# Expert weights in single transfers of 16 KB per partition, TensorE's loop over experts 8 to 27, and a reordered final expert

## The chip, the cores and the metric

The kernel runs on one core of a Trainium2 chip (trn2). The time is the device time of one execution in microseconds. A core has five engines with queues of their own: TensorE (PE; its weight loads are listed as PEld), VectorE (DVE), ScalarE (ACT), GpSimd (POOL) and SyncE (SP). Here SP issues all transfers but one. They run on 16 DMA engines, and each engine takes the rows of 8 of the 128 partitions. The engines meet at semaphores only.

## The reference

One layer of a decoder trunk for 256 tokens of width 1024: two token mixers in parallel, then 32 experts of which each token takes four.

```python
h = h + merged @ w_out                              # conv and attention mixers before it
hn = rmsnorm(h, norm_ffn_g)
logits = hn @ router_w + router_b
top_val, top_idx = lax.top_k(logits, TOP_K)         # 4 of 32
top_w = softmax(top_val)
# per expert e, for the tokens that chose it
gu = xb @ w_gate_up[e] + b_gate_up[e]               # 1024 x 2048, float32
gate = minimum(gu[:, :D_FF], 7.0)
up = clip(gu[:, D_FF:], -7.0, 7.0)
act = (up + 1.0) * (gate * sigmoid(1.702 * gate))
y = act @ w_down[e] + b_down[e]                     # 1024 x 1024, float32
out = rmsnorm_final(h + sum of y * top_w)
```

All weights are float32. An expert's are 8 MiB for gate and up and 4 MiB for down, 12 MiB in all; the 32 experts' are 384 MiB.

## The kernel before

**Stages.** The mixers take the first 290 us or so. Then the experts run one after the other. Each gathers up to 64 tokens into 64 slots by a product with a one-hot matrix (`gather`, L947), turns them over (`flip_gathered`, L976), multiplies with the gate and up weights (L1005), takes the clipped and gated product on DVE and ACT, turns it over (L1046), multiplies with the down weights (L1058), and adds the result to the tokens' sums in PSUM by a product with a 0/1 matrix (`scatter`, L981 and L983). The result is split in a high part `y_hi` (ACT) and the rest `y_lo` (DVE, L1597), so a scatter is two matmuls. The scatter of an expert is issued in the next one, ahead of its L1046; that of the last expert stands in `finish`.

**Units and buffers.** An expert's weights come in 6 units of 2 MiB, 16 KB per partition: four of gate and up (u = 0 to 3), two of down (u = 4 and 5). They lie in 11 buffers for the first 22 units, and after that in turn in 10. SP issues the transfer of a unit as soon as TensorE has counted the unit used that lay in its buffer (`unit_used`; `unit_ahead` says which that is). TensorE waits for the unit's own semaphore (`buffer_in`), in `wait_expert_unit`. In the last expert, units 3 and 5 come in two halves (`in_parts`, L587 and L588).

**Pairs.** In the experts 10 to 29 (`PAIRED_EXPERTS`) two neighbouring units come in one transfer, `load_pair` (L600): 4 MiB, 32 KB per partition, once both buffers are free. It signals the first unit's semaphore alone, and TensorE doesn't wait for the second. Elsewhere `load_expert_unit` (L590) brings one unit.

**Order of the work.** Every engine's order is written out by hand. On SP, DVE and ACT all 32 experts are unrolled. On TensorE experts 0 to 9 are unrolled, 10 to 29 run in a hardware loop of four rounds of five experts (`expert_passes`, `LOOP_FROM`, `LOOP_TO`, `PERIOD` = 5), and 30 and 31 are unrolled.

**An expert on DVE** (`body`): clip the gate (L1576), multiply it by the sigmoid that ACT made (L1579), wait for the up sums and clip them (L1581), `(up + 1) * gate` (L1585), then the weights of the slots and the 0/1 matrix (L1590, L1591), and two pieces of `y_lo` (L1597), one for each half of the columns.

**Finish.** TensorE scatters the last expert's two halves; ACT squares each sum (L1301), DVE multiplies by the gain (L1606), then root, reciprocal, scaling and the store.

Of the kernel before, what the change touches and what calls it, by code (L numbers as in the profile page):

```python
# [26 lines left out]
ALU = mybir.AluOpType  # L27
# [13 lines left out]
SWIGLU_LIMIT = 7.0  # L41
# [5 lines left out]
TT = SEQ // P  # L47
# [83 lines left out]
GU_UNITS = 4  # L131
DOWN_UNITS = 2
EXPERT_UNITS = GU_UNITS + DOWN_UNITS
# [4 lines left out]
FEWER_BUFFERS_FROM = 2 * BUFFERS  # L138
LAST_FIRST = (EXPERTS - 1) * EXPERT_UNITS
PERIOD = math.lcm(EXPERT_UNITS, TURN) // EXPERT_UNITS  # L140
LOOP_FROM = 2 * PERIOD
LOOP_TO = LOOP_FROM + (EXPERTS - 1 - LOOP_FROM) // PERIOD * PERIOD
PAIRED_EXPERTS = range(LOOP_FROM, LOOP_TO)


def buffer_place(i):

    return i % BUFFERS if i < FEWER_BUFFERS_FROM else (i - FEWER_BUFFERS_FROM) % TURN
# [7 lines left out]
def leads_pair(i):  # L156

    return i % 2 == 0 and i // EXPERT_UNITS in PAIRED_EXPERTS


def signals(i):

    return sum(buffer_place(j) == buffer_place(i) and not (j % 2 and leads_pair(j - 1)) for j in range(i + 1))
# [41 lines left out]
def build(nc, x, table, norm_mix_g, w_in, conv_w, w_conv_out, w_attn_out, w_out, norm_ffn_g, router_w,  # L205
          router_b, w_gate_up, b_gate_up, w_down, b_down, norm_final_g, out):
    with ExitStack() as ctx:
# [3 lines left out]
        def sem(name):  # L211
            return ctx.enter_context(nc.semaphore(name))
# [4 lines left out]
        def at(name, offset, shape, dt=F32):  # L217
            return nc.alloc_sbuf_tensor_at(name, shape, dt, offset=offset)
# [45 lines left out]
        y_hi = at("y_hi", from_a + 4 * 4 * HALF, [P, 2, HALF], F32R)  # L264
        y_lo = at("y_lo", from_a + 4 * 6 * HALF, [P, 2, HALF], F32R)
# [3 lines left out]
        scat_sb = at("scat_sb", where[0], [P, TT, P], F32R)  # L269
# [41 lines left out]
        def part(area, at, n):  # L311
            return area[:, at:at + n]

        gate_sb = part(area_a, 0, HALF)
        up_sb = part(area_a, HALF, HALF)
# [15 lines left out]
        ps = ctx.enter_context(nc.psum_tensor("ps", [P, 8, HALF], F32))  # L331


        GATE, UP, Y0, Y1 = 0, 1, 2, 3
# [18 lines left out]
        unit_used = sem("unit_used")  # L353
# [58 lines left out]
        up_ready = sem("up_ready")  # L412
# [10 lines left out]
        scattered = sem("scattered")  # L423
# [18 lines left out]
        def place(it, u, turn=None):  # L442

            if isinstance(it, int) and it < EXPERTS:
                i = it * EXPERT_UNITS + u
                return buffer_place(i), signals(i)
            if turn is not None:  # L450
                i = (LOOP_FROM + turn[1]) * EXPERT_UNITS + u
                return buffer_place(i), turn[0] * (PERIOD * EXPERT_UNITS // TURN) + signals(i)
            i = LAST_FIRST + u
            return buffer_place(i), it + (signals(i) + 1 - EXPERTS)
# [4 lines left out]
        def gathers(r, e):  # L459

            return e + 1 if isinstance(r, int) else r * (EXPERTS + 1) + e

        def is_last(it):
            return isinstance(it, int) and it == EXPERTS - 1
# [4 lines left out]

        def wait_expert_unit(eng, it, u, turn=None):  # L470

            if u % 2 and (turn is not None or isinstance(it, int) and leads_pair(it * EXPERT_UNITS + u - 1)):
                return
            at, loads = place(it, u, turn)
            eng.wait_ge(buffer_in[at], loads * 16)
# [14 lines left out]
        def expert_passes(eng, start, body, finish, end=None, loop=False):  # L490
# [3 lines left out]
            if loop:  # L494
                for e in range(LOOP_FROM):
                    body(0, e)
                with eng.Fori(0, (LOOP_TO - LOOP_FROM) // PERIOD) as j:
                    for c in range(PERIOD):
                        body(0, j * PERIOD + (LOOP_FROM + c), (j, c))
                for e in range(LOOP_TO, EXPERTS):  # L500
# [219 lines left out]
        def _(pe):  # L720
# [185 lines left out]
            for t in range(TT):  # L906
# [7 lines left out]
                      start=True, stop=False)  # L914
            pe.matmul(ps[:, COUNTS, EXPERTS:TT * EXPERTS], tb("ones"), chosen[:, 0, :],
                      start=False, stop=True).then_inc(routed, 1)

            for t in range(TT):
                mm = pe.matmul(ps[:, MOST, 0:EXPERTS], tb("ones"), chosen[:, t, :],
                               start=(t == 0), stop=(t == TT - 1))  # L920
# [57 lines left out]
                mm.then_inc(xg_flipped, 1)  # L978

            def scatter(t, n):  # L980
                pe.matmul(ps[:, 4 + 2 * t + n, :], scat_sb[:, t, :], y_hi[:, n, :],  # L981
                          start=False, stop=False, skip_group_check=True)
                return pe.matmul(ps[:, 4 + 2 * t + n, :], scat_sb[:, t, :], y_lo[:, n, :],  # L983
                                 start=False, stop=True, skip_group_check=True)

            def start(r):
                g = gathers(r, 0)
# [110 lines left out]
            def finish(r):  # L1098

                pe.wait_ge(scat_ready, (r + 1) * EXPERTS)  # L1100
                for n in range(2):
                    pe.wait_ge(y_hi_ready, r * (2 * EXPERTS) + (2 * EXPERTS - 1 + n))
                    pe.wait_ge(y_lo_ready, r * (2 * EXPERTS) + (2 * EXPERTS - 1 + n))
                    for t in range(TT):
                        scatter(t, n).then_inc(scattered, 1)

            expert_passes(pe, start, body, finish, loop=True)


# [206 lines left out]
        def _(dve):  # L1316
# [223 lines left out]
            def pick_bias(e):  # L1540
                for h in range(2):
                    column = tab[:, bass.ds(e + (TABLE["fold"][0] + h * EXPERTS), 1)]
                    last = dve.tensor_copy(pick[:, h, :], column.to_broadcast([P, SLOTS]))
                last.then_inc(pick_ready, 1)

            def start(r):
                if not isinstance(r, int):
                    dve.wait_ge(gathered, gathers(r, 0) - 1)
                    dve.wait_ge(stored, r * (2 * TT * 16))
                    dve.wait_ge(scattered, r * (2 * TT))  # L1550
                    dve.memset(scat_sb[:].bitcast(F32), 0.0)
                    dve.tensor_scalar(slot_of[:], slot_of[:], -float(SLOTS), None, ALU.add).then_inc(route_step, 1)
                    dve.wait_ge(route_step, r + ROUTE_STEPS)
                next_tokens(0)
                if isinstance(r, int):
                    count_most()
                    dve.wait_ge(logit_step, 1)
                pick_bias(0)
                if isinstance(r, int):
                    weigh()  # L1560

            def body(r, e):
                it = r * EXPERTS + e
                g = gathers(r, e)
                used = it * EXPERT_UNITS + N_MIX
                dve.wait_ge(gathered, g)
                if not is_last(it):
                    next_tokens(e + 1)
                if not (isinstance(it, int) and it == 0):
                    dve.wait_ge(scat_flipped, it)  # L1570
                for t in range(TT):
                    last = dve.tensor_scalar(whot[:, t, :], tb("slot"), slot_of[:, t, bass.ds(e, 1)],
                                             weight[:, t, bass.ds(e, 1)], ALU.is_equal, ALU.mult)
                last.then_inc(whot_ready, 1)
                dve.wait_ge(gate_summed, it + 1)
                dve.tensor_scalar(gate_sb, ps[:, GATE, :], SWIGLU_LIMIT, None, ALU.min).then_inc(gate_ready, 1)  # L1576
                dve.wait_ge(gate_ready, it + 1)
                dve.wait_ge(sig_ready, it + 1)
                dve.tensor_tensor(gate_sb, gate_sb, sig_sb, ALU.mult).then_inc(gated, 1)  # L1579
                dve.wait_ge(unit_used, used + GU_UNITS)  # L1580
                dve.tensor_scalar(up_sb, ps[:, UP, :], SWIGLU_LIMIT, -SWIGLU_LIMIT, ALU.min, ALU.max).then_inc(  # L1581
                    up_ready, 1)
                dve.wait_ge(gated, it + 1)
                dve.wait_ge(up_ready, it + 1)
                dve.scalar_tensor_tensor(out=act_sb, in0=up_sb, scalar=1.0, in1=gate_sb, op0=ALU.add,  # L1585
                                         op1=ALU.mult).then_inc(act_ready, 1)
                if not is_last(it):
                    pick_bias(e + 1)
                dve.wait_ge(scat_flipped, it + 1)
                dve.tensor_reduce(w_slot[:], ps[:, SCAT_T, 0:SEQ], AX_X, ALU.add).then_inc(slot_weighed, 1)  # L1590
                dve.tensor_scalar(scat_sb[:], ps[:, SCAT_T, 0:SEQ].rearrange("p (t s) -> p t s", t=TT), 0.0, None,  # L1591
                                  ALU.is_gt).then_inc(scat_ready, 1)
                for n in range(2):
                    if n == 1:
                        dve.wait_ge(unit_used, used + EXPERT_UNITS)
                    dve.wait_ge(y_hi_ready, it * 2 + (n + 1))
                    dve.scalar_tensor_tensor(out=y_lo[:, n, :], in0=ps[:, Y0 + n, :], scalar=w_slot[:, 0:1],  # L1597
                                             in1=y_hi[:, n, :].bitcast(F32), op0=ALU.mult,
                                             op1=ALU.subtract).then_inc(y_lo_ready, 1)
# [62 lines left out]
```

## Time and profile before

| | |
|---|---|
| median of 3 runs | 1207.99 us (1207.15 to 1208.13) |
| the profiled execution | 1207.33 us |
| its span, first to last instruction | 1205.4 us |
| PE busy | 1171.5 us, 97% |
| DVE, ACT, POOL busy | 355.3, 285.9, 154.8 us |
| moved by DMA | 453.98 MB, mean 377 GB/s |
| granted TensorE clock | 0.998 |

The span is cut into 40 slices of 30.1 us; the mixers fill the first ten. A busy PE is not PE at its peak, since matmuls are pipelined. What an engine waited for, and the chain of work that ended last, say more than its share. For a transfer the trace gives the start of its issue on SP and the time from there to its landing, which is when the last of the 16 DMA engines has signalled.

### The profile page before, as it was taken

What the parts mean: (1) busy time and instruction counts of PE and PEld (TensorE: products, weight loads), DVE (VectorE), ACT (ScalarE), POOL (GpSimd) and SP (SyncE); (2) the same over time, 40 slices, a digit from 0 to 9 for tenths busy, and PEclk for the clock granted to TensorE, in tenths of its full rate; (3) what the DMA queues carried; (4) which work ended last, traced back from release to release, by engine and by line L of the source; (5) the groups of instructions that cost most, each with busy time, mean ns of one, the idle gap of its engine ahead of it and who ended that gap; (6) DMA issues with size and microseconds to landing.
All of it is one profiled execution on the core that took longest, in us unless ns stands there. A gap on an engine that the chain in (4) does not pass through costs nothing.

```text
span 1205.4 us, 14670 instructions
## 1 busy us (share of the span) xinstructions
PE 1171.5 (97%) x6292; PEld 595.0 (49%) x6292; DVE 355.3 (29%) x706; ACT 285.9 (24%) x454; POOL 154.8 (13%) x60
## 2 busy tenths in 40 slices
PE   9999999999999999999999999999999999999996
PEld 8988888786333334433333333334333333333332
DVE  5647932353222222222222222222222222222212
ACT  6855544533111111111111111111111111111112
POOL 4552266763000000000000000000000000000000
PEclk9999999999999999999999999999999999999999
DMA  9965346778999999999999999999999999999995
GB/s 324 303 193 160 112 149 229 277 293 337 427 429 426 427 429 427 428 428 433 431 431 433 424 435 433 432 432 430 431 434 430 434 434 427 434 431 433 425 425 217
DMA packets 57170, 453.98 MB, mean 377 GB/s; under 512 B 5664, under 2 KB 26272, under 8 KB 39968
## 3 DMA queue, kind: packets, MB, share of 16 engines
q1 hardware_dynamic: 56976, 453.02, 91.4%
q8 instruction: 35, 0.57, 0.2%
q10 hardware_dynamic: 144, 0.26, 0.1%
q14 instruction: 15, 0.12, 0.0%
HBM read 452.22 MB, written 1.05 MB: 376 GB/s over the span
## 4 chain that ended last, share of the span: by engine, by line
PE 75%; DMA 17%; DVE 4%; ACT 2%; POOL 1%; issue 1%; SPq 0%; DVEq 0%; ACTq 0%
PE ps L1005 28%; DMA weights<-in_w_gate_up 16%; PE ps L1058 16%; PE ps L817 9%; PE ps L794 8%; PE ps L947 3%; PE ps L981 2%; PE ps L966 2%; PE ps L983 2%; PE ps L976 2%; PE ps L1046 1%; POOL w_lo L688 1%; DVE w_lo L1331 1%; ACT area_a L1285 1%; DMA h_tok<-in_x 0%
## 5 line engine op out<-in xcount | busy, mean ns | idle before, releaser
L1005 PE MATMUL ps<-weights,area_a 128*64 128x512 f32 x2048 | 459.4, 596 | 8.6 <-DMA weights<-in_w_gate_up 8.6
L1005 PEld LDWEIGHTS ps<-weights,area_a 128*64 128x64 f32 x2048 | 142.9, 137 | 281.9 <-issue 261.0
L1058 PE MATMUL ps<-weights,area_a 128*64 128x512 f32 x1024 | 226.8, 595 | 8.7 <-ACT area_a L1285 5.5
L1576 DVE TENSOR_SCALAR area_a<-ps 128x512 f32<-128x512 f32 x32 | 22.1, 692 | 437.3 <-PE ps L1005 437.3
L1058 PEld LDWEIGHTS ps<-weights,area_a 128*64 128x64 f32 x1024 | 75.8, 137 | 139.1 <-issue 130.8
L688 POOL TENSOR_TENSOR w_lo<-ring,w_hi 128x1024 fp32r<-128x1024 f32 x38 | 119.0, 3132 | 113.9 <-ACT w_hi L1126 102.5
L1597 DVE SCALAR_TENSOR_TENSOR y_lo<-ps,small,y_hi 128x512 fp32r<-128x512 f32 x64 | 48.0, 751 | 212.7 <-ACT y_hi L1290 182.7
L794 PE MATMUL ps<-a_hi,w_hi 128*128 128x256 f32 x320 | 91.8, 287 | 0.8 <-POOL w_lo L688 0.8
L794 PE MATMUL ps<-a_lo,w_hi 128*128 128x256 f32 x320 | 90.5, 283 | 0.0
L794 PE MATMUL ps<-a_hi,w_lo 128*128 128x256 f32 x320 | 90.4, 283 | 0.0
L1126 ACT CAST w_hi<-ring 128x2048 fp32r<-128x2048 f32 x37 | 70.6, 1909 | 75.2 <-PE ps L817 39.2
L1274 ACT COPY area_a<-ps 128x512 f32<-128x512 f32 x31 | 18.1, 585 | 280.2 <-PE ps L947 280.2
L1331 DVE TENSOR_TENSOR w_lo<-ring,w_hi 128x1024 fp32r<-128x1024 f32 x37 | 52.3, 1414 | 65.5 <-ACT w_hi L1126 65.4
L1276 ACT ACTIVATE area_a<-area_a 128x512 f32<-128x512 f32 x32 | 20.1, 629 | 210.9 <-DVE area_a L1576 210.9
L794 PEld LDWEIGHTS ps<-a_hi,w_hi 128*128 128x128 f32 x320 | 61.3, 191 | 2.7 <-issue 1.7
L1290 ACT ACTIVATE y_hi<-ps,small 128x512 fp32r<-128x512 f32 x32 | 22.0, 687 | 170.1 <-PE ps L1058 170.1
L794 PEld LDWEIGHTS ps<-a_lo,w_hi 128*128 128x128 f32 x320 | 61.3, 192 | 0.0
L794 PEld LDWEIGHTS ps<-a_hi,w_lo 128*128 128x128 f32 x320 | 61.3, 192 | 0.0
L947 PE MATMUL ps<-n_tok,tab 128*64 128x512 f32 x256 | 60.6, 592 | 0.0
L981 PE MATMUL ps<-y_hi,scat_sb 128*128 128x512 f32 x128 | 53.9, 421 | 0.9 <-ACT y_hi L1292 0.9
L983 PE MATMUL ps<-y_lo,scat_sb 128*128 128x512 f32 x128 | 50.6, 395 | 0.0
L817 PE MATMUL ps<-w_hi,a_hi 128*128 128x512 f32 x128 | 50.0, 391 | 0.2 <-DVE w_lo L1331 0.2
(167 smaller groups left out, 1033.8 us busy)
## 6 DMA issues: line engine op xcount, KB each, us to landing
weights<-in_w_gate_up SPq DMA_DIRECT2D x40, 4096.0 KB, 33.8
weights<-in_w_gate_up SPq DMA_DIRECT2D x47, 2048.0 KB, 12.8
weights<-in_w_down SPq DMA_DIRECT2D x20, 4096.0 KB, 35.2
weights<-in_w_down SPq DMA_DIRECT2D x23, 2048.0 KB, 14.0
ring<-in_w_in SPq DMA_DIRECT2D x31, 1024.0 KB, 6.5
ring<-in_w_conv_out SPq DMA_DIRECT2D x4, 1024.0 KB, 5.0
ring<-in_w_attn_out SPq DMA_DIRECT2D x2, 1024.0 KB, 7.2
ring_n<-in_w_out SPq DMA_DIRECT2D x2, 1024.0 KB, 6.2
```

What stands on the lines that cost most here:

```text
L688: pool.tensor_tensor(w_lo[n % AHEAD][:, UNIT // 2:], ring[slot_of_unit(n)][:, UNIT // 2:], w_hi[n % AHEAD][:, UNIT // 2:].bitcast(F32), AL ...
L794: mm = pe.matmul(ps[:, bank, m * COLS:(m + 1) * COLS], w_parts[wp][:, k, m * P:(m + 1) * P], x_parts[xp][:, k, :], start=(k + m + wp + xp ...
L817: mm = pe.matmul(ps[:, bank, :], x_parts[xp][:, KH * half + k, t * P:(t + 1) * P], w_parts[wp][:, k, :], start=(half + k + xp + wp == 0), ...
L947: mm = pe.matmul(ps[n * SLOTS:(n + 1) * SLOTS, XG, :], onehot[:, t, :], n_tok[:, t, n * HALF:(n + 1) * HALF], start=(t == 0), stop=(t == T ...
L966: pe.matmul(ps[h * SLOTS:(h + 1) * SLOTS, GATE + b, q * COLS:(q + 1) * COLS], pick[rows, q, :], b_gu[rows, :].rearrange("p (a h c) -> p h ...
L981: pe.matmul(ps[:, 4 + 2 * t + n, :], scat_sb[:, t, :], y_hi[:, n, :], start=False, stop=False, skip_group_check=True)
L983: return pe.matmul(ps[:, 4 + 2 * t + n, :], scat_sb[:, t, :], y_lo[:, n, :], start=False, stop=True, skip_group_check=True)
L1005: mm = pe.matmul(ps[h * SLOTS:(h + 1) * SLOTS, GATE + b, :], xg_t[:, 2 * (u % 2) + r2, (u // 2) * SLOTS:(u // 2 + 1) * SLOTS], cols[:, h], ...
L1058: return pe.matmul(ps[h * SLOTS:(h + 1) * SLOTS, Y0 + n, :], act_t[:, r2, v * SLOTS:(v + 1) * SLOTS], buffer_of(it, GU_UNITS + v, turn)[:, ...
L1126: act.copy(w_hi[n % AHEAD][:], ring[slot_of_unit(n)][:]).then_inc(hi_done, 1)
L1331: dve.tensor_tensor(w_lo[n % AHEAD][:, 0:UNIT // 2], ring[slot_of_unit(n)][:, 0:UNIT // 2], w_hi[n % AHEAD][:, 0:UNIT // 2].bitcast(F32), ...
L1597: dve.scalar_tensor_tensor(out=y_lo[:, n, :], in0=ps[:, Y0 + n, :], scalar=w_slot[:, 0:1], in1=y_hi[:, n, :].bitcast(F32), op0=ALU.mult, o ...
```

## The change

No pairs are left: `PAIRED_EXPERTS` is empty, so all units of all experts come by `load_expert_unit`, and TensorE waits for each. The loop on TensorE begins at expert 8 and ends before 28; experts 28 to 31 are unrolled behind it. In the last expert alone, DVE clips the up sums ahead of the multiplication by the sigmoid (`clip_up`). In `finish`, TensorE issues the two `y_hi` matmuls of a half ahead of its wait for `y_lo`.

```diff
-LOOP_FROM = 2 * PERIOD
+LOOP_FROM = 8
 LOOP_TO = LOOP_FROM + (EXPERTS - 1 - LOOP_FROM) // PERIOD * PERIOD
-PAIRED_EXPERTS = range(LOOP_FROM, LOOP_TO)
+PAIRED_EXPERTS = ()
...
         def wait_expert_unit(eng, it, u, turn=None):
 
-            if u % 2 and (turn is not None or isinstance(it, int) and leads_pair(it * EXPERT_UNITS + u - 1)):
+            if u % 2 and (isinstance(it, int) and leads_pair(it * EXPERT_UNITS + u - 1)):
                 return
...
             def scatter(t, n):
-                pe.matmul(ps[:, 4 + 2 * t + n, :], scat_sb[:, t, :], y_hi[:, n, :],
-                          start=False, stop=False, skip_group_check=True)
-                return pe.matmul(ps[:, 4 + 2 * t + n, :], scat_sb[:, t, :], y_lo[:, n, :],
-                                 start=False, stop=True, skip_group_check=True)
+                scatter_part(t, n, y_hi, False)
+                return scatter_part(t, n, y_lo, True)
+
+            def scatter_part(t, n, y, ends):
+                return pe.matmul(ps[:, 4 + 2 * t + n, :], scat_sb[:, t, :], y[:, n, :],
+                                 start=False, stop=ends, skip_group_check=True)
...
                 for n in range(2):
                     pe.wait_ge(y_hi_ready, r * (2 * EXPERTS) + (2 * EXPERTS - 1 + n))
+                    for t in range(TT):
+                        scatter_part(t, n, y_hi, False)
                     pe.wait_ge(y_lo_ready, r * (2 * EXPERTS) + (2 * EXPERTS - 1 + n))
                     for t in range(TT):
-                        scatter(t, n).then_inc(scattered, 1)
+                        scatter_part(t, n, y_lo, True).then_inc(scattered, 1)
...
+            def clip_up(it, used):
+                dve.wait_ge(unit_used, used + GU_UNITS)
+                dve.tensor_scalar(up_sb, ps[:, UP, :], SWIGLU_LIMIT, -SWIGLU_LIMIT, ALU.min, ALU.max).then_inc(
+                    up_ready, 1)
...
                 dve.tensor_scalar(gate_sb, ps[:, GATE, :], SWIGLU_LIMIT, None, ALU.min).then_inc(gate_ready, 1)
+                if is_last(it):
+                    clip_up(it, used)
                 dve.wait_ge(gate_ready, it + 1)
                 dve.wait_ge(sig_ready, it + 1)
                 dve.tensor_tensor(gate_sb, gate_sb, sig_sb, ALU.mult).then_inc(gated, 1)
-                dve.wait_ge(unit_used, used + GU_UNITS)
-                dve.tensor_scalar(up_sb, ps[:, UP, :], SWIGLU_LIMIT, -SWIGLU_LIMIT, ALU.min, ALU.max).then_inc(
-                    up_ready, 1)
+                if not is_last(it):
+                    clip_up(it, used)
```

SP's queue from expert 8 to expert 11, before:

```order
L590 DMA weights<-in_w_gate_up 128x4096 [waits unit_used] x4
L590 DMA weights<-in_w_down 128x4096 [waits unit_used] x2
L590 DMA weights<-in_w_gate_up 128x4096 [waits unit_used] x4
L590 DMA weights<-in_w_down 128x4096 [waits unit_used] x2
L600 DMA weights<-in_w_gate_up 128x8192 [waits unit_used] x2
L600 DMA weights<-in_w_down 128x8192 [waits unit_used]
L600 DMA weights<-in_w_gate_up 128x8192 [waits unit_used] x2
L600 DMA weights<-in_w_down 128x8192 [waits unit_used]
```

and after the change:

```order
L590 DMA weights<-in_w_gate_up 128x4096 [waits unit_used] x4
L590 DMA weights<-in_w_down 128x4096 [waits unit_used] x2
L590 DMA weights<-in_w_gate_up 128x4096 [waits unit_used] x4
L590 DMA weights<-in_w_down 128x4096 [waits unit_used] x2
L590 DMA weights<-in_w_gate_up 128x4096 [waits unit_used] x4
L590 DMA weights<-in_w_down 128x4096 [waits unit_used] x2
L590 DMA weights<-in_w_gate_up 128x4096 [waits unit_used] x4
L590 DMA weights<-in_w_down 128x4096 [waits unit_used] x2
```

From expert 10 to expert 29 an expert's three transfers of 4 MiB have become six of 2 MiB; nothing else moves on SP.

DVE in the last expert, before:

```order
L1576 TENSOR_SCALAR area_a<-ps 128x512 [waits gate_summed]
L1579 TENSOR_TENSOR area_a<-area_a 128x512 [waits sig_ready,gate_ready]
L1581 TENSOR_SCALAR area_a<-ps 128x512 [waits unit_used]
L1585 SCALAR_TENSOR_TENSOR area_a<-area_a 128x512 [waits up_ready,gated]
L1590 TENSOR_REDUCE small<-ps 128x1 [waits scat_flipped]
```

and after, where L1585, L1552, L1590 and L1595 are the same four steps in the order clip gate, clip up, multiply, combine:

```order
L1585 TENSOR_SCALAR area_a<-ps 128x512 [waits gate_summed]
L1552 TENSOR_SCALAR area_a<-ps 128x512 [waits unit_used]
L1590 TENSOR_TENSOR area_a<-area_a 128x512 [waits sig_ready,gate_ready]
L1595 SCALAR_TENSOR_TENSOR area_a<-area_a 128x512 [waits up_ready,gated]
L1600 TENSOR_REDUCE small<-ps 128x1 [waits scat_flipped]
```

The clip of the up sums has moved from behind the wait for the sigmoid to ahead of it.

PE's scatters in `finish`, before:

```order
L981 MATMUL ps<-y_hi,scat_sb 128x512 [waits y_lo_ready,y_hi_ready,scat_ready]
L983 MATMUL ps<-y_lo,scat_sb 128x512
L981 MATMUL ps<-y_hi,scat_sb 128x512
L983 MATMUL ps<-y_lo,scat_sb 128x512
L981 MATMUL ps<-y_hi,scat_sb 128x512 [waits y_lo_ready,y_hi_ready]
```

and after:

```order
L985 MATMUL ps<-y_hi,scat_sb 128x512 [waits y_hi_ready,scat_ready]
L985 MATMUL ps<-y_hi,scat_sb 128x512
L985 MATMUL ps<-y_lo,scat_sb 128x512 [waits y_lo_ready]
L985 MATMUL ps<-y_lo,scat_sb 128x512
L985 MATMUL ps<-y_hi,scat_sb 128x512 [waits y_hi_ready]
```

The wait for `y_lo` now stands behind the two `y_hi` matmuls of each half.

## Rows read from the trace of the kernel before

**Rows 1.** The page: busy tenths of the DMA engines in 40 slices of the span.

```profile
DMA  9965346778999999999999999999999999999995
```

**Rows 2.** Busy time by stretch (singles, pairs, singles); last columns clock, DMA share, GB/s.

```profile
310.00:530.00 220.00, 216.82 (x1097) 85.47 (x1098) 48.82 (x112) 30.57 (x56) 0.00 (x0) 1.00 1.01 427
560.00:1080.00 520.00, 509.01 (x2546) 195.78 (x2546) 113.69 (x261) 71.33 (x131) 0.00 (x0) 1.00 1.00 431
1130.00:1180.00 50.00, 48.88 (x250) 18.50 (x250) 9.64 (x23) 5.84 (x11) 0.00 (x0) 1.00 1.00 426
```

**Rows 3.** What PE waited for, 300 to 900 us: total, times, longest.

```profile
PE ps L1058 <- ACT area_a L1285: 3.1, 12, 0.3
```

**Rows 4.** The same view, 900 to 1130 us.

```profile
PE ps L1005 <- DMA weights<-in_w_gate_up: 8.1, 14, 0.9
```

**Rows 5.** The same view, 1130 to 1200 us.

```profile
PE ps L1005 <- DMA weights<-in_w_gate_up: 0.6, 1, 0.6
```

**Rows 6.** The chain that ended last: start us, us, what.

```profile
622.33 7.09 PE ps L1058 x32
...
650.04 7.09 PE ps L1058 x32
...
906.68 38.51 DMA weights<-in_w_gate_up
...
963.51 39.96 DMA weights<-in_w_gate_up
...
1022.07 40.37 DMA weights<-in_w_gate_up
...
1080.67 40.04 DMA weights<-in_w_gate_up
...
1135.53 39.74 DMA weights<-in_w_gate_up
```

**Rows 7.** A single unit's transfer in the early stretch: issue start, time to landing.

```profile
L590 SPq DMA_DIRECT2D weights<-in_w_down x1: 328/328/328, 328.9 to 328.9; - x1
...
DMA to landing us min/median/max: 11.0/11.0/11.0
```

**Rows 8.** The same view, 36 transfers later.

```profile
L590 SPq DMA_DIRECT2D weights<-in_w_down x1: 327/327/327, 498.8 to 498.8; - x1
...
DMA to landing us min/median/max: 17.3/17.3/17.3
```

**Rows 9.** Timeline of the end, all engines: start us, us, what, idle before it.

```profile
1181.59 0.69 DVE L1576 TENSOR_SCALAR area_a<-ps 128x512 f32<-128x512 f32 x1 [12.83 <-PE ps L1005]
...
1183.05 0.69 DVE L1579 TENSOR_TENSOR area_a<-area_a 128x512 f32<-128x512 f32 x1 [0.77 <-ACT area_a L1276]
...
1183.65 0.69 DVE L1581 TENSOR_SCALAR area_a<-ps 128x512 f32<-128x512 f32 x1
...
1184.07 0.40 PE L983 MATMUL ps<-y_lo,scat_sb 128*128 128x512 f32 x1
...
1184.45 0.69 DVE L1585 SCALAR_TENSOR_TENSOR area_a<-area_a 128x512 f32<-128x512 f32 x1
1185.20 0.75 PE L1046 MATMUL ps<-tab,area_a 128*128 128x128 f32 x4 [0.73 <-DVE area_a L1585]
...
1193.52 1.62 DVE L1597 SCALAR_TENSOR_TENSOR y_lo<-ps,small,y_hi 128x512 fp32r<-128x512 f32 x2 [6.56 <-ACT y_hi L1290]
...
1194.42 0.47 PE L981 MATMUL ps<-y_hi,scat_sb 128*128 128x512 f32 x1 [0.87 <-ACT y_hi L1292]
...
1195.16 0.58 ACT L1301 ACTIVATE ps<-ps 128x512 f32<-128x512 f32 x1 [0.87 <-PE ps L983]
```

**Rows 10.** The transfer of unit 4 of the last expert: issue start, time to landing.

```profile
L590 SPq DMA_DIRECT2D weights<-in_w_down x1: 2285/2285/2285, 1143.6 to 1143.6; - x1
...
DMA to landing us min/median/max: 41.6/41.6/41.6
```

**Rows 11.** Timeline of SP's last weight issue: start us, us of the issue.

```profile
1150.19 4.24 SPq L588 DMA_DIRECT2D weights<-in_w_down  x1
```

## Prediction
> **What bounds the kernel now.** The first view to read is the DMA line of the page [rows 1]. From the eleventh of the 40 slices on, some 300 us after the start, it shows 9 in every slice but the last: all 16 engines always have a packet. The table by stretch says the same in numbers [rows 2]: a share of 1.00 to 1.01, and 427 GB/s, 431 GB/s and 426 GB/s. The middle stretch is the one with pairs.
>
> PE looks full too, so the second view is what PE waited for. From 300 to 900 us no transfer is in its list; the longest wait is 0.3 us on ACT [rows 3]. PE needs 27.71 us for an expert (L1058 starts at 622.33 and 650.04 [rows 6]). But 12 MiB at 431 GB/s take 29.2 us. PE is faster than the transfers, and until 900 us it lives on units that landed ahead. Then the store is empty: from 900 to 1130 us it waits 14 times for gate and up weights [rows 4], and the chain that ended last goes through the transfers [rows 6]. In the last stretch there is one more such wait, of 0.6 us, and it ends at 1135.53 + 39.74 = 1175.27 [rows 5, 6]. From there a fixed tail of 30.1 us runs to the span's end at 1205.4. So **the end is the 1175.27 of the transfers plus the tail**, and the change touches both.
>
> **Part 1: 60 pairs become 120 singles.** 20 experts times 3. The bytes are the same, so only the time per byte counts. Landings are the exact measure.
>
> - Pairs: the chain's transfer waits end at 906.68 + 38.51 = 945.19, at 1003.47, 1062.44 and 1120.72 [rows 6], and each is two experts, six pairs, from the next. Two of the gaps are 58.28, or 9.713 us for a pair. The middle one is 58.97, longer by 0.7: a stray step.
> - Singles: unit 5 of one expert lands at 328.9 + 11.0 = 339.9 [rows 7], unit 5 of the sixth expert after it, 36 transfers later, at 498.8 + 17.3 = 516.1 [rows 8]. That is 4.894 us each, 9.789 for two.
>
> The difference is 0.076 us per pair, **60 times 0.076 = +4.6 us**, all of it on the path, because the 16 engines have no gap to hide it in. The rates of the table give nearly that: 251.7 MB take 584.0 us at 431 GB/s and 589.4 us at 427, +5.4 [rows 2]. I take 4.6, since landings carry no missing records and the rates are rounded.
>
> The nearest rows bound this term. Low: one stray step on the slowest DMA engine fewer than before; the two nearest are worth 0.7 (above) and some 0.7 in the last stretch (below), together 1.4, so +3.2. High: in the last stretch one pair and nine singles land between 1120.72 and 1175.27 [rows 6]. Less 9.71 for the pair that leaves 44.84, or 4.98 each, 0.09 more than the early ones. I don't take it for all, since one stray step of 0.7 in nine explains nearly all of it; it is the price of a rival below.
>
> Against this stands a rule of the Trainium skill, DMA: Bandwidth & Descriptors, section "Why small descriptors are slow (HBM only)": about three cycles of overhead for each packet, on a fabric of 850 MHz. Each engine gets 8 more packets for each pair split, 480 in all; by that rule they cost an estimated 1.7 us, and the sum would end at about 1208.7 rather than 1211.6. Rows 2 and 6 to 8 show nearly three times as much, and I follow the rows.
>
> **Part 2: SP.** It issues 60 more transfers, a third of a microsecond each in the usual case. Its last one took 4.24 us [rows 11], since the queue was full. SP has nothing else to do before the store, and a full queue is a busy one: nothing. If the queue were to run dry instead, each late issue would show as a lower DMA share.
>
> **Part 3: PE.** It waits for each unit rather than for each second one, and its loop covers experts 8 to 27, still four rounds of five; twelve experts stand outside it, as before. Any extra issue time is covered by the 27.71 us that PE needs against the 29.4 us (6 times 4.894) in which the transfers now bring an expert. If the cover were gone, each 0.1 us on an expert would count about 32 times; there are 1.6 us to spare.
> A unit that used to wait for its neighbour can be used 4.9 us sooner, and its buffer is given back sooner. In a stretch bound by the transfers that gains nothing: the queue is full already. At the end it gains nothing either, because the last two experts were singles before too, and PE was waiting at 1175.27.
>
> **Part 4: the final expert on DVE** [rows 9]. DVE clips the gate from 1181.59 to 1182.28, then waits 0.77 us for ACT's sigmoid, multiplies at 1183.05, clips up at 1183.65 and combines at 1184.45. The up sums are complete some 0.4 us after the gate's (two pairs of matmuls), so the clip can run from 1182.3 to 1183.0, inside that wait. The combining step follows the multiplication at about 1183.8 rather than 1184.45: **-0.65 us**. PE's last scatter ends at 1184.47, so L1046 can start at 1184.55 instead of 1185.20. L1058 then wants unit 4 at about 1185.8; it landed at 1143.6 + 41.6 = 1185.2 [rows 10], 0.6 us before. That cover is thin, but it stands. If unit 4 came late, up to all of this gain would go.
>
> **Part 5: the last scatter** [rows 9]. The two pieces of `y_lo` take 1.62 us from 1193.52, so the first is done at 1194.3. PE's first `y_hi` matmul starts at 1194.42, and ACT's first square at 1195.16. The first `y_hi` is ready by 1193.5, as DVE starts on it then. So with the new order both `y_hi` matmuls run before 1194.3, and the first `y_lo` matmul starts at 1194.4, where the `y_hi` did. The square begins one matmul step sooner, at 1194.85: **-0.3 us**. ACT's four squares run back to back, so this reaches the end. Bounds for parts 4 and 5 together: -0.6 if unit 4 eats half of part 4, -1.1 if every handover shortens.
>
> **The sum.** +4.6 - 0.65 - 0.3 = +3.65 us on the profiled execution's 1207.33, which is 1211.0. The median of the three runs lies 0.66 above that execution: 1207.99 + 3.65 = **1211.6 us**, 0.3% slower. A measurement of this kernel tells about 0.2% (2.4 us) from no change. The terms' bounds give 1210.1 (3.2 - 1.1) to, by the rates, 1212.8 (5.4 - 0.6).
>
> **The rivals.**
>
> - **The size of a transfer costs nothing.** The two rates would differ for another reason, such as what else runs in those stretches; this is also the case in which only the price by the page's rule is paid. Parts 4 and 5 remain: 1207.0 us. Against it: the rate goes 427, 431, 426 and thus falls again as soon as the pairs are over [rows 2].
> - **The full queue costs more.** With singles SP runs into a full queue not for a few issues but from the time PE's store is empty, about 907 us. For: in the only stretch where singles met a full queue they landed 4.98 us apart, not 4.89. About 44 units land from 907 to 1121, which makes 44 times 0.09 = 3.9 us on top: 1215.5. Against: the stray step.
> - **PE, not the transfers, sets the end: the faster side.** With pairs, PE sat at 1120.72 until both units of a pair were there, and ran from then on with one pause of 0.6 us in 54.6 us [rows 5, 6]. If the transfers were ahead of PE in the last two experts, the coarse wait would be what ends last, and singles would give back up to one unit, 4.9 us: 1207.99 - 4.9 - 0.95 = 1202.1. It decides from the point at which the wait at 1175.27 is nil. Against: it isn't nil, and later landings make it larger.
>
> **How the numbers follow.** The forecast has 0.77, the full queue 0.09, the free size 0.09, the faster side 0.05. Slower by over 0.2% means above 1210.4: the full queue, and the forecast but for its low end (0.06), 0.80. Within 0.2%: the free size and that low end, 0.15. Faster: 0.05. The range is 1209.6 to 1215.5: it holds the forecast with its bounds and half a microsecond of scatter below, and reaches to the full queue; the free size and the faster side are left out, 0.14.
>
> **What would show it.** Right: 431 GB/s is gone from the page's middle, all full slices show 425 to 429, a DMA share of 1.01; the last transfer wait of the chain ends near 1180; in the final expert the up clip lies between gate clip and multiplication; the tail behind that last wait is 29.2 us instead of 30.1. SP's issues grow to about 4 us from about 900 us on. Wrong: landings of singles closer than 4.85 or wider than 4.95 us, a last transfer wait of PE that is gone, a DMA share below 1.00, PE taking over 29 us for an expert before 900 us, or L1058 of the last expert waiting for a transfer.

## The result, and the profile after

The median is 1211.36 us over 7 runs (1211.16 to 1211.59), against 1207.99 us over 7 of the kernel before (1207.15 to 1208.48): a ratio of 1.003, with a 95% interval of 1.002 to 1.004. The kernel is slower by 0.3%, which is small but clear of the scatter. The profiled execution took 1211.3 us, with a span of 1209.5 us. The forecast was 1211.6.

The page's DMA line reads as before [rows 1]. The table by stretch of the changed kernel (columns as in rows 2):

```profile
310.00:530.00 220.00, 216.81 (x1098) 85.69 (x1098) 48.79 (x112) 30.65 (x56) 0.00 (x0) 1.00 1.01 428
560.00:1080.00 520.00, 509.18 (x2550) 194.37 (x2550) 113.43 (x260) 71.52 (x131) 0.00 (x0) 1.00 1.01 428
1130.00:1180.00 50.00, 45.41 (x231) 17.69 (x229) 10.23 (x24) 5.87 (x12) 0.00 (x0) 1.00 1.00 426
```

The middle stretch has fallen from 431 to 428 GB/s, the rate of the stretch ahead of it, with a share of 1.01 where it was 1.00 [rows 2]. The engines are as busy as before and move less, so the packets themselves take longer per byte.

The transfer waits in the chain that ended last, and beside them PE's own list of waits:

```profile
907.25 41.61 DMA weights<-in_w_gate_up
...
962.91 44.62 DMA weights<-in_w_gate_up
...
1021.87 45.10 DMA weights<-in_w_gate_up
...
1080.95 44.74 DMA weights<-in_w_gate_up
...
1136.27 44.01 DMA weights<-in_w_gate_up
```

```profile
PE ps L1007 <- DMA weights<-in_w_gate_up: 12.6, 17, 1.9
```

The waits end at 948.86, 1007.53, 1066.97, 1125.69 and 1180.28. The first and third gap are 58.67 and 58.72 for two experts, 4.89 us a unit; the kernel before had 58.28 [rows 6]. The second, 59.44, holds a stray step of 0.7 as before's second did. (A stray step is one landing that comes 0.7 to 1.5 us later behind the one ahead of it than all others do.) The last wait ends 5.01 us later than before's 1175.27. Behind it lie 29.2 us rather than 30.1. So 5.0 - 0.9 = 4.1 us more span, against 3.4 between the medians.

How much of the 5.0 belongs to the split pairs shows in the landing of the same two transfers on both sides of them: the last unit issued ahead of the first pair, and unit 5 of expert 29. The kernel before, each time the issue and its landing:

```profile
L590 SPq DMA_DIRECT2D weights<-in_w_down x1: 328/328/328, 526.6 to 526.6; - x1
...
DMA to landing us min/median/max: 20.4/20.4/20.4
...
L600 SPq DMA_DIRECT2D weights<-in_w_down x1: 328/328/328, 1089.1 to 1089.1; - x1
...
DMA to landing us min/median/max: 41.3/41.3/41.3
```

and the changed kernel:

```profile
L590 SPq DMA_DIRECT2D weights<-in_w_down x1: 328/328/328, 527.1 to 527.1; - x1
...
DMA to landing us min/median/max: 20.4/20.4/20.4
...
L590 SPq DMA_DIRECT2D weights<-in_w_down x1: 1116/1116/1116, 1090.3 to 1090.3; - x1
...
DMA to landing us min/median/max: 45.2/45.2/45.2
```

Before: 547.0 and 1130.4. After: 547.5 and 1135.5. The stretch has grown from 583.4 to 588.0, by **4.6 us**, which is the term. The other half microsecond was there before the first split pair (547.5 against 547.0).

The end of the changed kernel, DVE, PE and ACT (columns as in rows 9):

```profile
1186.60 0.69 DVE L1585 TENSOR_SCALAR area_a<-ps 128x512 f32<-128x512 f32 x1 [14.72 <-PE ps L1007]
...
1187.46 0.69 DVE L1552 TENSOR_SCALAR area_a<-ps 128x512 f32<-128x512 f32 x1 [0.17 <-PE ps L1007]
...
1188.07 0.69 DVE L1590 TENSOR_TENSOR area_a<-area_a 128x512 f32<-128x512 f32 x1
...
1188.79 0.69 DVE L1595 SCALAR_TENSOR_TENSOR area_a<-area_a 128x512 f32<-128x512 f32 x1
...
1190.80 7.09 PE L1060 MATMUL ps<-weights,area_a 128*64 128x512 f32 x32 [0.30 <-ACT area_a L1289]
...
1197.97 0.70 PE L985 MATMUL ps<-y_hi,scat_sb 128*128 128x512 f32 x2
1198.67 0.73 PE L985 MATMUL ps<-y_lo,scat_sb 128*128 128x512 f32 x2
1199.21 0.58 ACT L1305 ACTIVATE ps<-ps 128x512 f32<-128x512 f32 x1 [0.58 <-PE ps L985]
```

From the gate's clip to the combining step it is now 1188.79 - 1186.60 = 2.19 us; it was 1184.45 - 1181.59 = 2.86 [rows 9]. The up clip sits in the wait for the sigmoid, and DVE's multiplication shows no wait any more. Two `y_hi` matmuls run ahead of the first `y_lo`. From the combining step to ACT's first square it is 10.42 us, where it was 10.71. That makes 0.67 and 0.29 us.

### The profile page after: what moved, and what is told of

The parts are those of the page before. It is cut to its first block, busy times and chain, and to the rows that moved or that the text cites. A ratio compares the mean times of both kernels' runs of the same rounds, so it can differ in the third digit from the quotient of the medians.

```text
span 1209.5 us, 14729 instructions
## 1 busy us (share of the span) xinstructions
PE 1172.7 (97%) x6292; PEld 592.5 (49%) x6292; DVE 355.2 (29%) x706; ACT 286.5 (24%) x454; POOL 154.9 (13%) x60
## 4 chain that ended last, share of the span: by engine, by line
PE 73%; DMA 19%; DVE 4%; ACT 2%; POOL 1%; issue 1%; SPq 0%; DVEq 0%; ACTq 0%
PE ps L1007 27%; DMA weights<-in_w_gate_up 18%; PE ps L1060 16%; PE ps L817 9%; PE ps L794 7%; PE ps L985 4%; PE ps L947 3%; PE ps L966 2%; PE ps L1048 1%; PE ps L976 1%; POOL w_lo L688 1%; DVE w_lo L1335 1%; ACT area_a L1289 1%; DMA g_mix<-in_norm_mix_g 1%; DVE rows L1415 0%
## 5 line engine op out<-in xcount | busy, mean ns | idle before, releaser
L1007 PE MATMUL ps<-weights,area_a 128*64 128x512 f32 x2048 | 460.8, 596 | 12.7 <-DMA weights<-in_w_gate_up 12.6
L1060 PE MATMUL ps<-weights,area_a 128*64 128x512 f32 x1024 | 226.8, 595 | 8.7 <-ACT area_a L1289 5.5
L1585 DVE TENSOR_SCALAR area_a<-ps 128x512 f32<-128x512 f32 x32 | 22.1, 692 | 441.7 <-PE ps L1007 441.7
L1060 PEld LDWEIGHTS ps<-weights,area_a 128*64 128x64 f32 x1024 | 75.8, 137 | 139.1 <-issue 128.4
```

The costliest lines, as they stand in the source:

```text
L1007: mm = pe.matmul(ps[h * SLOTS:(h + 1) * SLOTS, GATE + b, :], xg_t[:, 2 * (u % 2) + r2, (u // 2) * SLOTS:(u // 2 + 1) * SLOTS], cols[:, h], ...
L1060: return pe.matmul(ps[h * SLOTS:(h + 1) * SLOTS, Y0 + n, :], act_t[:, r2, v * SLOTS:(v + 1) * SLOTS], buffer_of(it, GU_UNITS + v, turn)[:, ...
```

## The experiments

Four questions: is the sum additive, does the price hang on the transfer or on the packet, what are the stray steps between landings, and is there a better kernel. They ran in three batches, each with its own runs of the kernel before. Its median was 1207.43 us beside the first experiment, the two on pieces and the unrolled TensorE; 1207.51 beside the pairs undone alone, the pairs from expert 8 and both kernels with pairs from 4; and 1207.32 beside the other three. Differences "to before" are to the batch's own. The changed kernel's is +3.37 us, to a median of 1207.99; it wasn't run again, so what is compared with it carries some half a microsecond of doubt. The 95% interval of a distance to before is about 1.1 us to either side, and 1.7 where a kernel ran four or five times. Where the argument rests on less, the landings in the traces have to carry it.

### Both parts by themselves

The kernel before with the new final expert:

```diff
-LOOP_FROM = 8
+LOOP_FROM = 2 * PERIOD
...
-PAIRED_EXPERTS = ()
+PAIRED_EXPERTS = range(LOOP_FROM, LOOP_TO)
...
-            if u % 2 and (isinstance(it, int) and leads_pair(it * EXPERT_UNITS + u - 1)):
+            if u % 2 and (turn is not None or isinstance(it, int) and leads_pair(it * EXPERT_UNITS + u - 1)):
```

This diff is against the changed kernel, as are all that follow unless they say otherwise. The four kernels that begin their pairs at expert 4 or 6, and the one in pieces of 16 KB, build on this one, and their diffs show only what comes on top.

> The kernel before with the final expert and the last scatter as in the change: pairs in experts 10 to 29, loop 10 to 29. My theory (the change is the sum of a dearer transfer, +4.5 us, and a shorter tail, -0.95 us) gives 1207.0 us, 0.9 to 1.0 below before, the last transfer wait of the chain at 1175.3 again and 29.2 us behind it. Rival A (the tail's gain is real only because the transfers end later, and here unit 4 or the last scatter's inputs are late) gives 1207.6 to 1208.0. Rival B (the 0.58 us by which this execution's early stretch ran later belongs to the change) would show here as nothing, and the changed kernel would stay 4.4 us above this one.

Measured: 1206.37 us, -1.06 to before, ratio 0.9991 (0.9982 to 1.0). The interval just reaches 1, but of the 11 runs of this kernel none took over 1206.72 us, and of the 21 of the kernel before only one took less. The last transfer wait ends at 1135.92 + 39.57 = 1175.5, with 29.3 us behind it, where before had 30.1. The gain is there without later transfers (rival A is out).

The kernel before with its pairs undone, nothing else (diff against before):

```diff
-PAIRED_EXPERTS = range(LOOP_FROM, LOOP_TO)
+PAIRED_EXPERTS = ()
...
-            if u % 2 and (turn is not None or isinstance(it, int) and leads_pair(it * EXPERT_UNITS + u - 1)):
+            if u % 2 and (isinstance(it, int) and leads_pair(it * EXPERT_UNITS + u - 1)):
```

> The kernel before with its pairs undone and nothing else: loop 10 to 29, the old final expert. My theory: +4.5 us over before, 1211.9 where before is at 1207.4, 0.95 us over the changed kernel, with 30.1 us behind the last transfer wait. Rival (the loop's place is a part of the change's cost): less than 4.5 us over before.

Measured: 1212.10 us, +4.59 to before, ratio 1.0038 (1.0024 to 1.0052). The two parts sum to 4.59 - 1.06 = +3.53; the change as a whole is +3.37. In its trace DVE's final expert has the old distances, 1189.54 - 1186.67 = 2.87 us.

Pairs in the changed kernel's own loop:

```diff
-PAIRED_EXPERTS = ()
+PAIRED_EXPERTS = range(LOOP_FROM, LOOP_TO)
...
-            if u % 2 and (isinstance(it, int) and leads_pair(it * EXPERT_UNITS + u - 1)):
+            if u % 2 and (turn is not None or isinstance(it, int) and leads_pair(it * EXPERT_UNITS + u - 1)):
```

> The changed kernel with pairs in its loop's experts 8 to 27 (60 pairs again). It differs from pairs10_tail only in where the loop and the pairs lie. My theory (the loop's place costs nothing) gives the time of pairs10_tail, 1.0 us below before, within 0.4 us. Rival (the loop's place is part of what the change costs, as four experts stand behind it and two did) gives up to 0.5 us more than pairs10_tail.

Measured: 1206.58 us, -0.93 to before: as with the loop over 10 to 29. The loop's place costs nothing that can be told. With this, rival B is out as well: the early half microsecond goes with the execution, not with the change.

### The packet or the transfer

A descriptor is the order to move one contiguous piece; in these traces each piece of a partition is one data packet, and a unit or a pair has 128 of them, 8 on each engine. Gate and up pairs keep their one transfer of 4 MiB, but in two pieces for each partition:

```diff
-                    v = u // 2
-                    src = w_gate_up[bass.ds(e, 1), v * 4 * P:(v + 1) * 4 * P, :].rearrange(
-                        "e (p r) n -> p (e r n)", r=4)
...
+                    src = w_gate_up[bass.ds(e, 1), :, :].rearrange(
+                        "e (v p s r) n -> s p v (e r n)", v=2, s=2, r=2)[u // 2]
+                    sp.dma_start(side_by_side[at].rearrange("p (v n) -> p v n", v=2), src).then_inc(buffer_in[at], 16)
+                    return
...
-                                       xg_t[:, 2 * (u % 2) + r2, (u // 2) * SLOTS:(u // 2 + 1) * SLOTS], cols[:, h],
+                                       xg_t[:, 2 * s + r2, v * SLOTS:(v + 1) * SLOTS], cols[:, h],
```

The last two lines are TensorE's: it takes the rows in the order in which they now come.

> As pairs10_tail, but the 40 gate and up pairs of experts 10 to 29 are made of two pieces of 16 KB per partition each that don't lie side by side in memory, and TensorE takes them in the fitting order. 60 transfers as with pairs, but in the 40 the descriptors of singles. Theory D (the cost is the descriptor's: 8 more on each engine for each pair split, 0.074 us) gives 40 times 0.074 = 3.0 us more than pairs10_tail, 1210.0, and landings of these pairs 9.79 us apart. Theory T (the cost is the transfer's: its signal and its start) gives 1207.0 and 9.71 us. A cost of both lies between.

Measured: 1209.43 us, +2.00 to before and 3.06 above the same kernel with whole pairs. Theory D had 3.0, theory T nothing. Its transfer waits:

```profile
907.18 40.36 DMA weights<-in_w_gate_up
...
965.86 40.28 DMA weights<-in_w_gate_up
...
1024.73 40.45 DMA weights<-in_w_gate_up
...
1083.41 40.35 DMA weights<-in_w_gate_up
```

The first and the last gap, 58.60 and 58.58 us for two experts, are what four pairs of 9.79 and two of 9.71 make, 58.58; the middle one, 59.04, holds a stray step. As many transfers as with pairs, the descriptors of singles, and the price of singles.

The other way round, the same transfers and more descriptors, in the changed kernel for the experts 10 to 29:

```diff
+                elif isinstance(it, int) and 10 <= it < 30:
+                    if u < GU_UNITS:
+                        src = w_gate_up[bass.ds(e, 1), v * 4 * P:(v + 1) * 4 * P, :].rearrange(
+                            "e (s c p) n -> s p c (e n)", s=2, c=2)
+                    else:
+                        src = w_down[bass.ds(e, 1), :, :].rearrange("e (s c p r) n -> s p c (e r n)", s=2, c=2, r=2)
+                    sp.dma_start(buffer_of(it, u).rearrange("p (c n) -> p c n", c=2), src[half]).then_inc(
+                        buffer_in[at], 16)
```

This kernel leaves out the matching order on TensorE: experts 10 to 29 multiply with other rows than they should, so its output is not the reference's. Its work and its bytes are the same.

> The changed kernel, with the 120 units of experts 10 to 29 in pieces of 8 KB per partition, in as many transfers. Each partition gets other rows of the weights than the reference wants, so the experts 10 to 29 multiply with rows in another order; the amount of work and of bytes is the same. Theory D: 8 more descriptors on each engine for each of 120 units, 0.074 us each, 8.9 us more than the changed kernel: 1220.3 us, landings 4.97 us apart. Theory T: no change, 1211.4, 4.89 us apart. If the reading pattern itself costs, more than 1220.3.

Measured: 1219.76 us, +12.33 to before, 8.96 more than the changed kernel's +3.37; theory D had 8.9. Its middle stretch, and two of its waits:

```profile
560.00:1080.00 520.00, 502.45 (x2508) 191.12 (x2508) 112.37 (x257) 70.04 (x128) 0.00 (x0) 1.00 1.01 422
```

```profile
1060.42 33.85 DMA weights<-in_w_gate_up
...
1100.16 33.84 DMA weights<-in_w_gate_up
```

They end 39.73 us apart, eight units, or 4.97 each. So a descriptor has a fixed price here: 0.076 us for 8 on each engine, 9 to 10 ns each, the same from 32 KB to 16 KB as from 16 KB to 8 KB. The order of reading changes as well: a pair reads 4 MiB that lie together, a single every other 16 KB of them, and a unit in pieces of 8 KB reads 2 MiB that lie together again. The price for a piece is the same in all of them, so it goes by their number and not by the pattern.

The packets confirm it. The pages' rows for the queue that brings the weights, of the kernel before, the changed one, the one in pieces of 16 KB and the one in pieces of 8 KB:

```profile
q1 hardware_dynamic: 56976, 453.02, 91.4%
...
q1 hardware_dynamic: 65616, 453.02, 91.5%
...
q1 hardware_dynamic: 62096, 453.02, 91.3%
...
q1 hardware_dynamic: 80976, 453.02, 91.8%
```

The 60 split pairs brought 8640 packets, 144 each: 128 pieces and 16 of 4 bytes that go with the second transfer. The 40 pairs in pieces brought 5120, and the 120 units in halves 15360, 128 each. In the packet records of these traces a piece of 32 KB takes 1.218 us (median), one of 16 KB 0.614 and one of 8 KB 0.313, so two halves take 10 to 12 ns longer than the whole.

### The stray steps

TensorE's experts unrolled:

```diff
-            expert_passes(pe, start, body, finish, loop=True)
+            expert_passes(pe, start, body, finish)
```

> The changed kernel with TensorE's 32 experts all unrolled, no loop. The stray steps of 0.7 to 1.5 us between landings: theory F (each comes from a fetch of instructions on the DMA engine that is the slowest at that time) expects 15 experts' code more to be fetched, some 24 more instruction packets of 16 KB over the 16 engines, at 1.45 us each 24 / 16 x 1.45 = 2.2 us on each engine: 1213.5 us, and more or larger stray steps between 650 and 1080 us. Rival (stray steps have nothing to do with instructions): 1211.4, unless TensorE's issue is slower.

Measured: 1213.06 us, +5.63 to before, 2.26 more than the changed kernel. The page's row on instruction packets, of which the changed kernel has 35:

```profile
q8 instruction: 51, 0.84, 0.3%
```

Sixteen more, not 24, as many as there are DMA engines. That the time agrees with the 2.2 us of the expectation is luck in part, since that came from the larger count. The landings have the additional steps where they were expected, of 1.3 and 1.2 us at 695 and 902 us, where the changed kernel has none.

The other way, the loop over 6 to 30, with code of 12 experts rather than 17:

```diff
-LOOP_FROM = 8
+LOOP_FROM = 6
```

> The changed kernel with TensorE's loop over experts 6 to 30, nothing else. Theory F: 5 experts' code less, some 5 instruction packets of 35 less, and the slowest DMA engine is held up 0 to 1.4 us less: 0.7 us below the changed kernel, 1210.3 where before is at 1207.5. Rival: the same as the changed kernel, 3.4 us over before.

Measured: 1209.27 us, +1.95 to before, 1.42 less than the changed kernel, where 0.7 was expected. The row:

```profile
q8 instruction: 29, 0.48, 0.2%
```

Six packets less. Both distances are to a changed kernel of another batch, and from the landing at about 365 us to that of unit 4 of the last expert the traces have 825.2 us in the changed kernel, 828.4 unrolled and 824.7 with the longer loop: 3.2 more and 0.5 less. So more code costs clearly, and less code gives back something between 0.5 and 1.4 us.

The packet records show how a fetch gets into the path. From 330 to 1185 us the changed kernel has 24 instruction packets: 17 of 16 KB, and 7 of 8 KB on another queue. Exactly 24 of its weight packets take over 0.75 us, where the median is 0.61, and each of them starts within 0.02 us of the end of one of the instruction packets. A packet of 16 KB lasts 1.02 to 1.11 us and lengthens the weight packet behind it by 0.46 to 0.55, which is 1.56 us together; one of 8 KB costs 0.7 to 1.0 us. These are the sizes of the stray steps, and the one at 1018 us comes after an 8 KB packet at 1015.

The engines don't even out what one of them lost: from the first to the last of a transfer's 16 signals it is 1.8 us for the one that lands at 345 us, 3.3 at 523, and 4.6 for unit 4 of the last expert (8.2 unrolled). Between the steps this lag shrinks by no more than 0.3 us. So a fetch delays a landing only if it falls on the engine that is last or makes it the last. The trace doesn't name the engine of a packet, so which ones the fetches hit stays open; it is the likely reason why the cost doesn't follow the count.

### A better kernel

Pairs from expert 4 on:

```diff
-PAIRED_EXPERTS = range(LOOP_FROM, LOOP_TO)
+PAIRED_EXPERTS = range(4, LOOP_TO)
```

> As pairs10_tail, but with pairs from expert 4 on: 78 pairs, 18 more. Theory D (8 descriptors less on each engine for a pair, 0.076 us): 18 times 0.076 = 1.4 us less than pairs10_tail, 2.4 us below before. Rival E (so early the queue is short, so that a pair that has to wait for two free buffers lets engines run dry): a DMA share below 1.00 between 390 and 540 us, and no gain or a loss.

Measured: 1207.64 us, +0.13 to before and 1.2 above pairs from 10. A miss: rival E held. Its stretches:

```profile
300.00:380.00 80.00, 78.27 (x401) 30.30 (x401) 16.58 (x37) 12.52 (x23) 0.00 (x0) 1.00 1.01 424
380.00:420.00 40.00, 39.71 (x208) 15.14 (x202) 7.80 (x19) 4.91 (x9) 0.00 (x0) 1.00 0.97 409
420.00:460.00 40.00, 39.42 (x196) 16.45 (x194) 9.73 (x22) 5.69 (x11) 0.00 (x0) 1.00 1.00 432
```

Where pairs begin, the engines run dry: 409 GB/s at a share of 0.97. The first pair lands 14.0 us after its issue, less than three units' worth of queue, and a pair is issued only when its second buffer is free. The next stretch has 432. Pairs from expert 8 don't show this: their first pair lands 16.2 us after its issue, and its landings are 9.7 us apart from the start.

The same with the loop over 5 to 29:

```diff
-LOOP_FROM = 2 * PERIOD
+LOOP_FROM = 5
```

> As pairs4_tail, with TensorE's loop over experts 5 to 29, so that the code of 12 experts is fetched rather than of 17. Theory F (an instruction fetch of 16 KB holds up one DMA engine by 1.45 us, and the slowest engine sets each landing): unrolling 15 experts' code brought 16 packets and 2.0 to 2.6 us; 5 fewer should take away 5 or 6 packets of 35 and 0 to 1.4 us, about 0.7 us: 3.1 us below before. Rival: nothing, 2.4 us below before.

Measured: 1206.81 us, -0.70 to before, 0.8 less than without the loop's new place. The expected 3.1 below before failed with the pairs' part. The loop's part agrees with the expected 0.7, but is too small to be told from the scatter of these two kernels (1206.76 to 1210.26 and 1205.28 to 1207.91).

Pairs from expert 6:

```diff
-PAIRED_EXPERTS = range(LOOP_FROM, LOOP_TO)
+PAIRED_EXPERTS = range(6, LOOP_TO)
```

> As pairs10_tail, but with pairs from expert 6 on: 72 pairs, 12 more. With pairs from expert 4 on the DMA share fell to 0.97 between 380 and 420 us, and two steps between landings were some 2 us too long. If that is the short queue of the early experts (theory E), from expert 6 on the queue is long enough: a share of 1.00 there, and 12 times 0.076 = 0.9 us less than pairs10_tail, 2.0 us below before. If it still runs dry: no gain.

Measured: 1206.43 us, -0.89 to before. No gain over pairs from 10 (-1.06), so still a miss. The stretch, and the worst five microseconds in it:

```profile
420.00:460.00 40.00, 39.42 (x196) 16.60 (x196) 9.73 (x22) 5.68 (x11) 0.00 (x0) 1.00 1.00 419
...
435.00:440.00 5.00, 5.00 (x36) 1.85 (x33) 1.71 (x5) 0.60 (x1) 0.00 (x0) 1.00 0.94 367
```

419 GB/s where 427 to 432 are normal, with a share that is full over the whole stretch but not at 435 us. The first pair lands 12.7 us after its issue, and the second 12.3 us behind it, where 9.7 is the rule. Four experts of pairs should gain 0.9 us and lose about as much where they begin.

Loop and pairs over 6 to 30:

```diff
-LOOP_FROM = 2 * PERIOD
+LOOP_FROM = 6
```

> Pairs and TensorE's loop over experts 6 to 30, with the new final expert. 75 pairs, code of 12 experts fetched. Theory: 1.1 us less than pairs10_tail by the pairs, and up to 0.7 us less by the code, 2.5 us below before. The pair granularity now reaches to expert 30. The faster rival of the prediction (a coarse wait of PE near the end costs) expects the last expert to begin later behind its transfers and up to 1 us of this to be lost.

Measured: 1206.04 us, -1.28 to before, ratio 0.9987 (0.9978 to 0.9996). The lowest of all by its median, though not told apart from pairs from 10 (-1.06), and 4.65 us better than the change by each one's distance to before. It is 1.2 short of what was expected: the dry spot eats the pairs, and what the code gives is not seen apart from that. The last expert's wait shows no loss by the coarser grain: PE waited 16 times with the longest at 0.9 us, where the kernel with pairs from 10 has 15 and 0.9.

## Why the prediction was right, and where a step missed

**The bound.** Right. The end is the last transfer wait plus a tail: 1180.28 and 29.2 us, forecast "near 1180" and 29.2.

**Part 1, the pairs.** 4.6 us forecast; 4.6 in the landings, 4.59 for this part alone. The argument from landings held to a tenth; the one from the rounded rates gave 5.4. That the two distances agree to a hundredth is luck, as the interval of the second is 1.7 us to either side. The two experiments on pieces show the mechanism, which the prediction left open: descriptors, not transfers. The cost of a piece is 9 to 10 ns of its engine's time.

The Trainium skill, DMA: Bandwidth & Descriptors, section "Why small descriptors are slow (HBM only)", has a fixed overhead of about 3 cycles for each packet. At the 850 MHz of that page that is an estimated 3.5 ns, or 1.7 us for the change. The runs agree that the price goes by the packet, and have it nearly three times as large.

**Part 2, SP.** Costs nothing, as forecast, but the picture was wrong. The forecast was that issues grow to about 4 us from about 900 us on. Of the issues from 948 to 1120 us the median is 0.33 us and the longest 1.5:

```profile
L590 SPq DMA_DIRECT2D weights<-in_w_gate_up x24: 327/328/1445, 948.2 to 1110.3; - x24
L590 SPq DMA_DIRECT2D weights<-in_w_down x12: 327/328/1547, 967.5 to 1119.6; - x12
```

The long ones came only in the last expert, as before [rows 11]. The likely reason, not tested: with PE waiting for each unit, SP issues at PE's pace, one in and one out, and the queue seldom fills.

**Part 3, PE.** Costs nothing, as forecast. Six waits in the loop rather than three didn't show, and the loop's place alone is within 0.2 us. The prediction counted the twelve experts outside the loop, but not what they stand for: how much code is fetched. The loop's place was neutral only because 8 to 27 leaves as many outside as 10 to 29 did, and both kernels fetch 35 packets of 16 KB.

**Parts 4 and 5, the tail.** -0.65 and -0.3 forecast, -0.67 and -0.29 in the trace, -1.06 by the median for both. Unit 4 was still on time: L1060 started at 1190.80 without a transfer wait.

**The rivals.** The size costs nothing: out, by 4.59 us. The full queue at 1215.5: out; the 4.98 us of the last stretch held a stray step of 0.7 us, and the landings stayed 4.89 apart, even beside the issues of 3.3 and 4.1 us in the last expert. What the prediction left without a cause, the stray step, is the instruction fetch. PE at the end: out; its last wait on a transfer stayed, and pairs up to expert 30 show no loss there.

## What to carry to other kernels

When the DMA engines never pause, count descriptors: the time is bytes plus a fixed price for each contiguous piece, and the landings of equal transfers, many apart, give it to a tenth of a microsecond where a column of rates doesn't. Larger transfers pay only as long as the queue is deep enough that waiting for the second buffer doesn't let it run dry (here 16 us from issue to landing were enough, 14 were not); so start with small ones and join them once the queue has grown. When you decide what to unroll, think of the instruction fetches as well: they take turns on the same DMA engines as the data.

## What the runs showed of the hardware that was not expected

- One descriptor costs a fixed 9 to 10 ns on its DMA engine beyond its bytes, between 32 and 16 KB as between 16 and 8 KB. One transfer more, with the descriptors unchanged, costs nothing measurable: a pair in two pieces lands 9.79 us behind the one ahead of it, as do two singles.
- Instruction fetches reach the end: a packet of 16 KB takes 1.56 us from its DMA engine, where as many bytes of weights take 0.61. Sixteen more cost 2.3 us of 1211, though 16 such packets are under 0.1% of the bytes.
- A landing waits for the slowest of 16 engines, and in a queue that never empties the others don't make up for what that one lost: from first to last engine the lag grew from 1.8 us to 4.6 over the experts, and to 8.2 with TensorE unrolled.
